# Odd mixer: the logarithms of the decays taken inside the input product

## The chip, the cores and the metric

The kernel runs on one core of one Trainium2 chip. The metric is the device time of one execution in microseconds, the median of several. A profile of one execution, taken by the hardware profiler, gives every instruction of every engine: TensorE (PE; its weight loads are PEld), VectorE (DVE), ScalarE (ACT), GpSimd (POOL) and SyncE (SP, which issues most of the DMAs).

## The reference, cut to what matters

The network is a chain of two blocks of two layers, 256 tokens and 256 context tokens of 1024 features, all in float32. Layer 1 of the first block has the "odd mixer", a gated linear recurrence with 8 heads of 128 and two directions:

```python
def hgrn2_gates(p_state, lb):
    v = p_state[..., :HG_VAL].reshape(b, n, HG_HEADS, HG_DV)
    f_raw = p_state[..., HG_VAL:].astype(jnp.float32).reshape(b, n, 2, HG_HEADS, HG_DK)
    f = lbh + (1.0 - lbh) * jax.nn.sigmoid(f_raw)
    return v, 1.0 - f, jnp.log(f)

def odd_mixer(hc, hl, w_in, lb, norm_g, w_out, rows, need_ctx):
    pl = to_col_major(hl, rows) @ w_in
    q_l = jax.nn.silu(pl[..., :HG_KEY])...
    v_l, k_l, lf_l = hgrn2_gates(pl[..., st0:], lb)
    ...
    # per direction: the context's scan gives the state, then the scan over the 256 tokens
    y_lat = from_col_major(hgrn2_readout(os_l[0] + os_l[1], pl[..., HG_KEY:st0], norm_g) @ w_out, rows)
```

So from one input product come q, g, v and the decay f (two directions), then k = 1 - f and log f, and the recurrence needs both. After the mixer come a mixture of 16 experts and the second block.

## The kernel before, in words

The kernel is a chain of stages. Each is one block in which the five engines run their own instruction lists, tied by semaphores; at its end the semaphores are cleared and all engines meet at a barrier (`stage`, L94 to L100). Nothing of a stage starts before all engines have left the one before.

Weights come through a ring of four areas: A and B (128x4096 floats, 2 MB each), C and D (128x2048, 1 MB each). `plan` (L150) lists what each area gets next; `Ring.load` (L77) issues the next transfer of an area once a given semaphore has reached a count. The last user of an area issues the load for the next stage, so a stage finds its first weights there.

The stages around the change, in order:

- `experts` (L1268), layer 0: 23 tiles, of which the last 7 are overflow tiles that may be unused. On SP, at the last tile, the elif at L1402 loads into A, B, C and D what comes next: A and B get the first two panels of the odd mixer's input weights, C and D the first down-projection weights of layer 1's experts. Then SP stores the last output rows (L1375), and once they have landed GpSimd gathers them back (L1427).
- `rms_norm` (L397) writes the normed activations H (128 x 8 x 512 floats).
- `odd_in` (L2254), the input product. 10 panels of 512 columns in HG_ORDER = (6, 7, 8, 9, 4, 5, 0, 1, 2, 3), each of 8 pieces p, through areas A and B in turn. A piece is split by ScalarE into a high part (`hi`, L2332, 128x512) and by VectorE into the rest (`lo`, L2354); three slots hold the pieces, so `hi(p)` waits until TensorE has used piece p - 3, and both engines work two pieces ahead. TensorE multiplies 12 times per piece (L1263 to L1265): with 512 columns for the first 6 panels, with 256 for the last 4. H is read only at the start, when it is split into x_high (L2334) and x_low (L2384). The first four panels are f: ScalarE takes them with a sigmoid (`take`, L2322, for panel n - 1 at piece 1 of panel n) into K, and VectorE makes f of them in 16 parts of 128x512 (`decay`, L2361 and L2363), during panels 1 to 4. Panels 4 and 5 are V (a copy of 128x2048, L2320), the last four are Q and G (Silu, L2316).
- `log_decay` (L2403), a stage of its own: ScalarE takes 4 logarithms of 128x2048 from K into LF (L2410), VectorE turns each row of K into 1 - f behind it (L2416). LF is 128 x 4 x 2048 floats, allocated for it.
- `recurrence` (L2418), 16 units (8 heads, 2 directions). For each, TensorE makes cumulative sums of LF and the transpose of K (`front`), ScalarE four exponentials (L2523 to L2531), GpSimd and VectorE products, TensorE scores, states and outputs. AM and S, small working tiles, lie in the second halves of H; the outputs go to the first halves of H.
- `head_norm_gate` (L2612), in place on the first halves of H.
- `out_projection` (L490), 8 pieces of 128x1024 from A and B, split by ScalarE (L549) and VectorE (L564); SP (L534) loads A after 4 pieces and B after 8.
- `rms_norm`, then `expert_pairs` (L1756), layer 1's experts, which starts from what A, B, C and D hold and issues 12 transfers for a second expert (L1881).

The same `recurrence` and `head_norm_gate` serve a mixer of the second block as well.

Of the kernel before, what the change touches and what calls it, by code (L numbers as in the profile page):

```python
# [14 lines left out]
P = 128  # L15
# [99 lines left out]
class Program:  # L115
# [374 lines left out]
    def out_projection(self, panels, kchunks, rhs, layer, tokens, permuted=False, scale=None):  # L490
# [18 lines left out]
        with ExitStack() as ctx:  # L509
# [4 lines left out]
            with stage(nc, "x_hi x_lo hi_done lo_done pieces_used added") as (block, s):  # L514
# [753 lines left out]
    def experts(self, layer, tokens):  # L1268
# [30 lines left out]
        with ExitStack() as ctx:  # L1299
# [60 lines left out]
            with stage(nc, names) as (block, s):  # L1360
# [4 lines left out]
                def _(sp):  # L1365
# [888 lines left out]
    def odd_in(self, Q, G, V, K):  # L2254
# [8 lines left out]
        with ExitStack() as ctx:  # L2263
# [11 lines left out]
            with stage(nc, "rows_in link exps xh_done xl_done hi_done lo_done used taken f_scaled f_done") as (block, s):  # L2275
# [49 lines left out]
                def _(act):  # L2325
# [7 lines left out]
                    for k in range(KD):  # L2333
                        nc.scalar.activation(xh[:, k, :], H[:, k, :], ACT.Copy).then_inc(s["xh_done"], 1)  # L2334
                        if k < 2:
                            hi(k)
                    for p in range(NP * KD):
                        n, k = divmod(p, KD)
                        if p + AHEAD < NP * KD:
                            hi(p + AHEAD)  # L2340
                        if (n, k) == (0, 4):
                            act.wait_ge(s["link"], 2)
                            nc.scalar.activation(rows[:], rows[:], ACT.Exp).then_inc(s["exps"], 1)
                        if k == 1 and n >= 1:
                            take(act, n - 1)
# [3 lines left out]
                def _(dve):  # L2349
# [37 lines left out]
                    for p in range(NP * KD):  # L2387
# [7 lines left out]
                        if 1 <= n <= 4 and k >= 4:  # L2395
                            if k == 4:
                                dve.wait_ge(s["taken"], n)
                            decay(n - 1, k - 4)
        for a in "AB":
            ring.used[a] += 5  # L2400
        ring.chunks += NP

    def log_decay(self, K, LF):  # L2403

        nc = self.nc
        with stage(nc, "ln_done k_done") as (block, s):
            @block.scalar
            def _(act):
                for t in range(NT):
                    nc.scalar.activation(LF[:, t, :], K[:, t, :], ACT.Ln).then_inc(s["ln_done"], 1)  # L2410

            @block.vector
            def _(dve):
                for t in range(NT):
                    dve.wait_ge(s["ln_done"], t + 1)
                    nc.vector.tensor_scalar(K[:, t, :], K[:, t, :], -1.0, 1.0, ALU.mult, ALU.add).then_inc(s["k_done"], 1)  # L2416

    def recurrence(self, units, lf, kt, kall, q, v, v2, mids, out, context):  # L2418
# [5 lines left out]
        nc, ps, H = self.nc, self.ps, self.H  # L2424
        N = len(units)
        nt = NT if context else 2
        with ExitStack() as ctx:
# [9 lines left out]
            AM = H[:, 4:6, SEQ:TT]  # L2437

            def S(b, n):
                return H[:, 2 * b + n // 2, SEQ + (n % 2) * P:SEQ + (n % 2 + 1) * P]  # L2440
# [171 lines left out]
    def head_norm_gate(self, O, pairs, scale, G):  # L2612

        nc, ps = self.nc, self.ps
        with ExitStack() as ctx:
# [3 lines left out]
            with stage(nc, "squared totals rooted inverted diag_made spread scaled gated") as (block, s):  # L2619
# [23 lines left out]
                def _(dve):  # L2643
# [6 lines left out]
                    for j in range(pairs):  # L2650
# [4 lines left out]
                        nc.vector.tensor_tensor(O(j), O(j), G(j), ALU.mult).then_inc(s["gated"], 1)  # L2655

    def odd_mixer(self):
        with ExitStack() as ctx:
# [15 lines left out]
            self.recurrence(units, lf=lambda u, t: LF[:, t, cols(u)], kt=lambda u, t: K[:, t, cols(u)],  # L2674
                            kall=lambda u: K[:, :, cols(u)], q=lambda u: Q[:, units[u][0], :],
                            v=lambda u, t: V[:, t, head(u)], v2=lambda u: V[:, 0:2, head(u)], mids=(31, 32),
                            out=lambda u: self.H[:, units[u][0], 0:SEQ], context=True)
            self.head_norm_gate(lambda j: self.H[:, 2 * j:2 * j + 2, 0:SEQ], 4, self.v("hg_g"), lambda j: G[:, 2 * j:2 * j + 2, :])
        self.out_projection("AB", KD, lambda k: self.H[:, k, 0:SEQ], 1, SEQ, permuted=True)
# [889 lines left out]
    def hybrid_mixer(self):  # L3569
        H = self.H  # L3570
        with ExitStack() as ctx:
# [14 lines left out]
                        v2=lambda u: GV[:, 0:2, u * P:(u + 1) * P], mids=(63, 0), out=lambda u: H[:, 4 + u, 0:SEQ], context=False)  # L3586
            self.recurrence(**spec)
            self.head_norm_gate(lambda j: H[:, 4 + 2 * j:6 + 2 * j, 0:SEQ], 2, self.v("gla_g"), lambda j: GR[:, 2 * j:2 * j + 2, :])
# [556 lines left out]
```

## Time and profile before

| what | value |
|---|---|
| median of 3 runs | 3020.09 us (3019.73 to 3020.34) |
| span of the profiled execution | 3020.4 us |
| mean granted TensorE clock | 0.935 of full |
| PE, DVE, ACT, POOL busy | 88%, 58%, 44%, 8% |

The profiled execution's own time is not listed beside its span. The span (first to last instruction) lies within 0.3 us of the median of the runs, so what lies around it is nothing to reckon with here. The page's busy shares are averages over many stages with different limits; for a change in one place the rows of that place decide.

### The profile page before, as it was taken

Reading aid. Unit: us, or ns where it says so; the run is one execution under the profiler, and the core shown is the slowest. Engines: PE = TensorE matmul, PEld = TensorE weight load, DVE = VectorE, ACT = ScalarE, POOL = GpSimd, SP = SyncE. Lnnn points to the kernel's source line nnn. Section 1 sums busy time; section 2 is a strip of 40 time slices with the busy share of each in tenths; the row PEclk is TensorE's granted clock in tenths of the full one; section 3 lists DMA queues with packets and bytes.
Section 4 is the critical chain, followed back from the end, with each engine's and each line's share of the span. In section 5 each row is a group of like instructions: output and inputs, shape, how many; then the busy total and the mean of one; then the engine's idle time right before and its main releaser. Section 6 shows DMA issues by size and latency. Waiting matters only on the chain. (4 is left out here: it accounts for less than half of the span.)

```text
span 3020.4 us, 37400 instructions
## 1 busy us (share of the span) xinstructions
PE 2671.5 (88%) x14137; PEld 2060.2 (68%) x14137; DVE 1758.4 (58%) x2721; ACT 1318.6 (44%) x2053; POOL 253.6 (8%) x234
## 2 busy tenths in 40 slices
PE   6999886959999968978689987989799899788998
PEld 4666565847888856878633336878678788787786
DVE  3799878448999956446410005536555555557554
ACT  2323264227888844342310005435444444436443
POOL 1000046000111010015000000002100000110000
PEclk8999988979999978989789998999899999988999
DMA  6555500229997142230379994433145454420442
GB/s 271 206 213 217 201 1 1 104 89 341 413 413 280 50 167 78 104 112 1 130 291 410 411 342 179 173 137 141 49 161 189 148 198 176 149 109 9 187 181 77
DMA packets 94498, 536.84 MB, mean 178 GB/s; under 512 B 10864, under 2 KB 12272, under 8 KB 70640
## 3 DMA queue, kind: packets, MB, share of 16 engines
q1 hardware_dynamic: 87408, 509.45, 44.8%
q0 software_dynamic: 6768, 24.64, 2.2%
q8 instruction: 114, 1.87, 0.3%
q14 instruction: 64, 0.52, 0.1%
q10 hardware_dynamic: 144, 0.35, 0.0%
HBM read 599.94 MB, written 22.54 MB: 206 GB/s over the span
## 5 line engine op out<-in xcount | busy, mean ns | idle before, releaser
L1263 PE MATMUL ps<-w_hi,x_hi 128*128 128x512 f32 x1136 | 454.9, 400 | 14.7 <-DVE w_lo L2776 8.2
L1264 PE MATMUL ps<-w_lo,x_hi 128*128 128x512 f32 x1136 | 448.0, 394 | 0.0
L1265 PE MATMUL ps<-w_hi,x_lo 128*128 128x512 f32 x1136 | 447.9, 394 | 0.0
L1263 PEld LDWEIGHTS ps<-w_hi,x_hi 128*128 128x128 f32 x1136 | 216.8, 191 | 60.0 <-DVE w_lo L2776 8.7
L1265 PEld LDWEIGHTS ps<-w_hi,x_lo 128*128 128x128 f32 x1136 | 216.7, 191 | 46.9
L1264 PEld LDWEIGHTS ps<-w_lo,x_hi 128*128 128x128 f32 x1136 | 217.0, 191 | 43.7
L1263 PE MATMUL ps<-x_hi,w_hi 128*128 128x512 f32 (+1 forms) x512 | 204.7, 400 | 24.9 <-DVE x_lo L571 15.9
L1263 PE MATMUL ps<-w_hi,hidden_hi 128*128 128x512 f32 x536 | 210.8, 393 | 7.8 <-DVE hidden_lo L2943 6.0
L1265 PE MATMUL ps<-w_hi,hidden_lo 128*128 128x512 f32 x536 | 209.1, 390 | 0.0
L1264 PE MATMUL ps<-w_lo,hidden_hi 128*128 128x512 f32 x536 | 208.7, 389 | 0.0
L1264 PE MATMUL ps<-x_lo,w_hi 128*128 128x512 f32 (+1 forms) x512 | 197.8, 386 | 0.0
L1265 PE MATMUL ps<-x_hi,w_lo 128*128 128x512 f32 (+1 forms) x512 | 197.4, 386 | 0.0
L2938 DVE TENSOR_TENSOR w_lo<-weights_A,w_hi 128x1024 fp32r<-128x1024 f32 x96 | 117.6, 1225 | 111.6 <-ACT w_hi L2893 111.6
L2893 ACT ACTIVATE w_hi<-weights_A 128x1024 fp32r<-128x1024 f32 x96 | 101.9, 1062 | 154.2 <-PE ps L1265 107.1
L2037 PE MATMUL ps<-second_weights,x_turned 128*64 128x512 f32 x384 | 168.7, 598 | 0.0
L802 DVE SCALAR_TENSOR_TENSOR normed<-u,vectors,normed 128x512 f32<-128x512 f32 x240 | 165.1, 778 | 0.0
L1263 PEld LDWEIGHTS ps<-x_hi,w_hi 128*128 128x128 f32 x512 | 98.8, 193 | 77.6 <-issue 26.6
L2938 DVE TENSOR_TENSOR w_lo<-weights_B,w_hi 128x1024 fp32r<-128x1024 f32 x80 | 97.3, 1225 | 82.3 <-ACT w_hi L2893 82.3
L1616 DVE TENSOR_TENSOR w_lo<-weights_A,w_hi 128x1024 fp32r<-128x1024 f32 x92 | 112.1, 1221 | 17.8 <-ACT w_hi L1545 16.1
L1263 PEld LDWEIGHTS ps<-w_hi,hidden_hi 128*128 128x128 f32 x536 | 100.6, 188 | 28.8 <-issue 8.8
L2893 ACT ACTIVATE w_hi<-weights_B 128x1024 fp32r<-128x1024 f32 x80 | 84.1, 1061 | 79.5 <-PE ps L1265 79.5
L1263 PE MATMUL ps<-w_pieces,x_high 128*128 128x512 f32 (+1 forms) x272 | 100.7, 370 | 16.2 <-DVE w_pieces L2354 11.5
(696 smaller groups left out, 5775.8 us busy)
## 6 DMA issues: line engine op xcount, KB each, us to landing
weights_A<-in_moe_gate SPq DMA_DIRECT2D x132, 512.0 KB
weights_B<-in_moe_up SPq DMA_DIRECT2D x132, 512.0 KB
weights_A<-in_ffn_gu SPq DMA_DIRECT2D x24, 2048.0 KB, 7.8
weights_B<-in_ffn_gu SPq DMA_DIRECT2D x20, 2048.0 KB, 7.9
weights_C<-in_moe_down SPq DMA_DIRECT2D x66, 512.0 KB
weights_D<-in_moe_down SPq DMA_DIRECT2D x66, 512.0 KB
weights_C<-in_ffn_down SPq DMA_DIRECT2D x24, 1024.0 KB, 6.8
second_weights<-in_moe_gate SPq DMA_DIRECT2D x44, 512.0 KB
```

The source lines that it names most:

```text
L802: nc.vector.scalar_tensor_tensor(out=out, in0=windows(c, j), scalar=self.v("cf_w", KD * j + c), in1=out, op0=ALU.mult, op1=ALU.add).then_i ...
L1263: nc.tensor.matmul(out, w_hi, x_hi, start=first, stop=False)
L1264: nc.tensor.matmul(out, w_hi, x_lo, start=False, stop=False)
L1265: return nc.tensor.matmul(out, w_lo, x_hi, start=False, stop=last)
L1616: V.tensor_tensor(wl[:, n % SLOTS, :], raw(kind, j), wh[:, n % SLOTS, :].bitcast(F32), ALU.subtract).then_inc(s["lo_done"], 1)
L2037: last = nc.tensor.matmul(ps[half, GB if kind == "G" else UB, :], xT[:, i % 2, k, half], raw(h, kind, j)[:, cols], start=(k == 0), stop=(k ...
L2893: nc.scalar.activation(wh[:, m % SLOTS, :], raw(kind, b, j), ACT.Copy).then_inc(s["hi_done"], 1)
L2938: V.tensor_tensor(wl[:, m % SLOTS, :], raw(kind, b, j), wh[:, m % SLOTS, :].bitcast(F32), ALU.subtract).then_inc(s["lo_done"], 1)
```

## The change

It removes the stage `log_decay`. In `odd_in`, ScalarE takes 16 logarithms of 128x512, one with each piece of the sixth and seventh panel (p = 40 to 55), behind that piece's `hi(p + 2)`; VectorE makes 1 - f of the same part two pieces later, behind its `lo(p + 2)`. The logarithms of the forward direction go to H (free once x_low is made), those of the backward direction to C and D. So C and D are no longer loaded at the end of layer 0's experts, but at the start of the odd mixer's out-projection, ahead of A and B on SP. The outputs of the recurrence and its working tiles get tiles of their own, where the separate LF was, and the last product of `head_norm_gate` writes to H.

```diff
-    def out_projection(self, panels, kchunks, rhs, layer, tokens, permuted=False, scale=None):
+    def out_projection(self, panels, kchunks, rhs, layer, tokens, permuted=False, scale=None, late=""):
...
                 def _(sp):
+                    for area in late:
+                        ring.load(sp, area, None)
                     for i, area in enumerate(panels):
                         ring.load(sp, area, per * parts * (i + 1), s["lo_done"])
...
-                        elif (kind, j) in (("G", 3), ("U", 3), ("D", 1), ("D", 3)):
-                            area = {("G", 3): "A", ("U", 3): "B", ("D", 1): "C", ("D", 3): "D"}[kind, j]
-                            ring.load(sp, area, n + 1, s["lo_done"])
+                        elif (kind, j) in (("G", 3), ("U", 3)):
+                            ring.load(sp, {"G": "A", "U": "B"}[kind], n + 1, s["lo_done"])
...
+                    def log(q):
+
+                        i, t = divmod(q, NT)
+                        if q == 0:
+                            act.wait_ge(s["xl_done"], KD)
+                        act.wait_ge(s["f_done"], q + 1)
+                        nc.scalar.activation(LF(i // 2, t)[:, (i % 2) * 512:(i % 2 + 1) * 512], K[:, t, i * 512:(i + 1) * 512],
+                                             ACT.Ln).then_inc(s["ln_done"], 1)
                     for p in range(NP * KD):
                         n, k = divmod(p, KD)
                         if p + AHEAD < NP * KD:
                             hi(p + AHEAD)
+                        if 5 * KD <= p < 7 * KD:
+                            log(p - 5 * KD)
...
                             decay(n - 1, k - 4)
+                        if 5 * KD + 2 <= p < 7 * KD + 2:
+                            i, t = divmod(p - 5 * KD - 2, NT)
+                            rest = K[:, t, i * 512:(i + 1) * 512]
+                            dve.wait_ge(s["ln_done"], p - 5 * KD - 1)
+                            nc.vector.tensor_scalar(rest, rest, -1.0, 1.0, ALU.mult, ALU.add).then_inc(s["k_done"], 1)
...
-    def log_decay(self, K, LF):
-
-        nc = self.nc
-        with stage(nc, "ln_done k_done") as (block, s):
...
-            AM = H[:, 4:6, SEQ:TT]
+            AM = scratch[:, 4:6, :]
...
-                        nc.vector.tensor_tensor(O(j), O(j), G(j), ALU.mult).then_inc(s["gated"], 1)
+                        nc.vector.tensor_tensor(out(j), O(j), G(j), ALU.mult).then_inc(s["gated"], 1)
...
-            self.odd_in(Q, G, V, K)
-            LF = self.sb(ctx, "log_f", [P, NT, 2 * D])
-            self.log_decay(K, LF)
+            forward = self.H[:].rearrange("p k t -> p (k t)").rearrange("p (t d) -> p t d", d=D)
+
+            def LF(d, t):
+
+                return forward[:, t, :] if d == 0 else self.ring.buf["CD"[t // 2]][:, (t % 2) * D:(t % 2 + 1) * D]
+            self.odd_in(Q, G, V, K, LF)
+            O = self.sb(ctx, "head_outputs", [P, 8, SEQ])
+            scratch = self.sb(ctx, "states_and_scores", [P, 6, SEQ])
...
-        self.out_projection("AB", KD, lambda k: self.H[:, k, 0:SEQ], 1, SEQ, permuted=True)
+        self.out_projection("AB", KD, lambda k: self.H[:, k, 0:SEQ], 1, SEQ, permuted=True, late="CD")
```

## Rows read from the trace of the kernel before

**Rows 1.** The head of the page: the span.
```profile
span 3020.4 us, 37400 instructions
```
**Rows 2.** Timeline around the log stage: start us, us, engine, line, operation, xcount, idle before.
```profile
1323.40 1.02 ACT L2316 ACTIVATE g<-ps 128x1024 f32<-128x1024 f32 x1 [3.69 <-PE ps L1265]
1325.14 1.28 ACT L2410 ACT_TABLE_LOAD   x1 [0.72 <-PEq L100]
1326.44 7.31 ACT L2410 ACTIVATE log_f<-k 128x2048 f32<-128x2048 f32 x4
...
1333.78 1.23 DVE L2416 TENSOR_SCALAR k<-k 128x2048 f32<-128x2048 f32 x1 [0.57 <-ACT log_f L2410]
1335.94 1.28 ACT L2523 ACT_TABLE_LOAD   x1 [2.19 <-PEq L100]
...
1335.98 1.19 PE L2453 MATMUL ps<-constants,log_f 128*128 128x128 f32 x4 [12.62 <-PEq L100]
```
**Rows 3.** Busy time by window: PE, PEld, DVE, ACT, POOL, clock, DMA share, GB/s.
```profile
1285.00:1300.00 15.00, 15.00 (x125) 14.81 (x124) 7.19 (x11) 8.40 (x12) 0.00 (x0) 1.00 0.51 166
```
**Rows 4.** Waits in the input product, 1125 to 1325 us: total, times, longest.
```profile
ACT w_pieces L2332 <- PE ps L1265: 103.9, 69, 2.2
```
**Rows 5.** Timeline of ScalarE in the input product, late panels.
```profile
1268.92 0.63 ACT L2332 ACTIVATE w_pieces<-weights_B 128x512 fp32r<-128x512 f32 x1 [2.09 <-PE ps L1265]
...
1279.05 1.86 ACT L2320 ACTIVATE v<-ps 128x2048 f32<-128x2048 f32 x1
...
1290.04 0.63 ACT L2332 ACTIVATE w_pieces<-weights_B 128x512 fp32r<-128x512 f32 x1 [0.81 <-PE ps L1265]
...
1292.90 1.14 ACT L2332 ACTIVATE w_pieces<-weights_B 128x512 fp32r<-128x512 f32 x2
...
1296.04 0.63 ACT L2332 ACTIVATE w_pieces<-weights_B 128x512 fp32r<-128x512 f32 x1 [1.06 <-PE ps L1265]
```
**Rows 6.** Timeline of ScalarE where another stage takes a logarithm of 128x512.
```profile
2078.59 0.63 ACT L3427 ACTIVATE gla_mag<-gla_mag 128x512 f32<-128x512 f32 x1
2079.13 1.02 ACT L3391 ACTIVATE w_pieces<-weights_B 128x256 fp32r<-128x256 f32 x3
```
**Rows 7.** VectorE groups by shape, 1130 to 1337 us: count, busy, mean ns.
```profile
L2416 DVE TENSOR_SCALAR k<-k 128x2048 f32<-128x2048 f32 x4 | 4.9, 1228 | 9.7 <-ACT log_f L2410 9.7
...
L2381 DVE TENSOR_SCALAR lb_rows<-lb_rows 128x1024 f32<-128x1024 f32 x1 | 0.7, 686 | 0.0
```
**Rows 8.** Windows (columns as in 3) at the start of the recurrence.
```profile
1335.60:1339.00 3.40, 3.02 (x14) 3.05 (x15) 1.33 (x3) 1.28 (x1) 1.83 (x2) 0.50 0.01 2
1339.00:1342.40 3.40, 1.53 (x13) 1.32 (x13) 1.41 (x3) 1.51 (x4) 2.17 (x3) 1.00 0.00 0
1342.40:1345.80 3.40, 3.40 (x15) 3.04 (x14) 1.61 (x6) 0.00 (x0) 1.24 (x2) 0.50 0.01 2
```
**Rows 9.** ScalarE's last exponential of the first unit and of the last two of 16.
```profile
1340.36 0.41 ACT L2531 ACTIVATE exp_gcum<-gcum 128x256 f32<-128x256 f32 x1
...
1421.92 0.40 ACT L2531 ACTIVATE exp_gcum<-gcum 128x256 f32<-128x256 f32 x1
1427.61 0.40 ACT L2531 ACTIVATE exp_gcum<-gcum 128x256 f32<-128x256 f32 x1
```
**Rows 10.** DMA issues of 1040 to 1500 us: xcount, KB each, us to landing.
```profile
weights_C<-in_moe_down SPq DMA_DIRECT2D x1, 1024.0 KB, 6.7
```
**Rows 11.** Timelines of SP and POOL at the end of layer 0's experts.
```profile
1084.11 0.34 SPq L84 DMA_DIRECT2D weights_C<-in_moe_down  x1
...
1099.43 0.99 POOL L1427 DMA_INDIRECT tile_rows<-y_slots,two_rows_int  x1 [67.65 <-DMA y_slots<-tile_out]
```
**Rows 12.** Timelines of ACT and SP, from the out-projection to layer 1's experts.
```profile
1452.70 1.06 ACT L549 ACTIVATE w_hi<-weights_A 128x1024 fp32r<-128x1024 f32 x1 [9.96 <-PEq L100]
...
1461.13 0.33 SPq L84 DMA_DIRECT2D weights_A<-in_moe_gate  x1
...
1495.04 1.87 SPq L1881 DMA_DIRECT2D second_weights<-in_moe_gate  x4
```

More of the change, by code:

```diff
@@ L2252, with odd_in @@
     HG_ORDER = (6, 7, 8, 9, 4, 5, 0, 1, 2, 3)
-    def odd_in(self, Q, G, V, K):
+    def odd_in(self, Q, G, V, K, LF):
         nc, ring, ps, H = self.nc, self.ring, self.ps, self.H
@@ L2274, in banks @@
                 return slice(4 * (i % 2), 4 * (i % 2) + 4)
-            with stage(nc, "rows_in link exps xh_done xl_done hi_done lo_done used taken f_scaled f_done") as (block, s):
+            with stage(nc, "rows_in link exps xh_done xl_done hi_done lo_done used taken f_scaled f_done ln_done k_done") as (block, s):
                 @block.sync
@@ L2401, in odd_in, with recurrence @@
         ring.chunks += NP
-    def log_decay(self, K, LF):
-        nc = self.nc
-        with stage(nc, "ln_done k_done") as (block, s):
[L2407 to L2424, printed above, removed]
+    def recurrence(self, units, lf, kt, kall, q, v, v2, mids, out, context, scratch):
+        nc, ps = self.nc, self.ps
         N = len(units)
@@ L2435, in recurrence @@
             VH = self.sb(ctx, "v_halves", [P, 2, 2, 2, P])
-            AM = H[:, 4:6, SEQ:TT]
+            AM = scratch[:, 4:6, :]
             def S(b, n):
-                return H[:, 2 * b + n // 2, SEQ + (n % 2) * P:SEQ + (n % 2 + 1) * P]
+                return scratch[:, 2 * b + n // 2, (n % 2) * P:(n % 2 + 1) * P]
             GC, KX, KT, ATT, CS, O, S0 = range(7)
@@ L2610, in _, with head_norm_gate @@
                         take_outputs(u)
-    def head_norm_gate(self, O, pairs, scale, G):
+    def head_norm_gate(self, O, pairs, scale, G, out):
         nc, ps = self.nc, self.ps
@@ L2673, in head @@
                 return slice(units[u][0] * P, (units[u][0] + 1) * P)
-            self.recurrence(units, lf=lambda u, t: LF[:, t, cols(u)], kt=lambda u, t: K[:, t, cols(u)],
+            self.recurrence(units, lf=lambda u, t: LF(units[u][1], t)[:, head(u)], kt=lambda u, t: K[:, t, cols(u)],
                             kall=lambda u: K[:, :, cols(u)], q=lambda u: Q[:, units[u][0], :],
                             v=lambda u, t: V[:, t, head(u)], v2=lambda u: V[:, 0:2, head(u)], mids=(31, 32),
-                            out=lambda u: self.H[:, units[u][0], 0:SEQ], context=True)
-            self.head_norm_gate(lambda j: self.H[:, 2 * j:2 * j + 2, 0:SEQ], 4, self.v("hg_g"), lambda j: G[:, 2 * j:2 * j + 2, :])
-        self.out_projection("AB", KD, lambda k: self.H[:, k, 0:SEQ], 1, SEQ, permuted=True)
+                            out=lambda u: O[:, units[u][0], :], context=True, scratch=scratch[:])
+            self.head_norm_gate(lambda j: O[:, 2 * j:2 * j + 2, :], 4, self.v("hg_g"), lambda j: G[:, 2 * j:2 * j + 2, :],
+                                lambda j: self.H[:, 2 * j:2 * j + 2, 0:SEQ])
+        self.out_projection("AB", KD, lambda k: self.H[:, k, 0:SEQ], 1, SEQ, permuted=True, late="CD")
     def norm_turned(self, gain):
@@ L3585, in hybrid_mixer @@
                         q=lambda u: GQ[:, u, :], v=lambda u, t: GV[:, t, u * P:(u + 1) * P],
-                        v2=lambda u: GV[:, 0:2, u * P:(u + 1) * P], mids=(63, 0), out=lambda u: H[:, 4 + u, 0:SEQ], context=False)
+                        v2=lambda u: GV[:, 0:2, u * P:(u + 1) * P], mids=(63, 0), out=lambda u: H[:, 4 + u, 0:SEQ], context=False,
+                        scratch=H[:, 0:6, SEQ:TT])
             self.recurrence(**spec)
-            self.head_norm_gate(lambda j: H[:, 4 + 2 * j:6 + 2 * j, 0:SEQ], 2, self.v("gla_g"), lambda j: GR[:, 2 * j:2 * j + 2, :])
+            outputs = lambda j: H[:, 4 + 2 * j:6 + 2 * j, 0:SEQ]
+            self.head_norm_gate(outputs, 2, self.v("gla_g"), lambda j: GR[:, 2 * j:2 * j + 2, :], outputs)
             self.attention(4, 1, lambda c, a: Q[:, 2 * c + a, :], lambda c, a: K[:, 2 * c + a:2 * c + a + 1, :],
```

## The prediction

> **What bounds the kernel now.** The page's head gives the span, 3020.4 us [rows 1]; nothing in it says which stage limits, so I read stage by stage. First the timeline around the log stage [rows 2]. The last work of the input product is ScalarE's take of G, which ends at 1323.40 + 1.02 = 1324.42. Then comes a chain with nothing beside it: 0.72 us of barrier, a table load of 1.28, four logarithms in 7.31, VectorE's last complement, which ends at 1333.78 + 1.23 = 1335.01. The first product of the recurrence starts at 1335.98, and its row says that TensorE was idle for 12.62 us and was released by the queue (the barrier), not by data. So this stage lies wholly on the path that sets the end: no other engine works and no transfer is waited for.
>
> Then the stage that is to take this work. In a window of its narrow panels TensorE is busy 15.00 of 15.00 us with 125 matmuls [rows 3], so 0.12 us each and 12 x 0.12 = 1.44 us a piece; ScalarE is busy 8.40 of the 15, VectorE 7.19. The table of waits shows who waits for whom: ScalarE waited for TensorE 69 times, 103.9 us in all [rows 4]. TensorE bounds this stage, and ScalarE and VectorE have room. How much, the timeline of ScalarE tells [rows 5]: in a wide panel 2.09 us idle ahead of a split of 0.63 (2.72 a piece), in a narrow one 0.81 ahead of 0.63 (1.44 a piece).
>
> **The change, part by part.**
>
> *The stage goes.* From ScalarE's end at 1324.42 to the stage's own end at 1335.01 are 10.59 us [rows 2]. The barrier and the start of the recurrence behind it (0.97 us) are paid after the input product instead: TensorE's pause should go from 12.62 to about 2.0 us. Term: **-10.6 us**.
>
> *Logarithms in the wide panel* (p = 40 to 47). One of 128x512 takes 0.63 us in the one row that has this shape, and the next instruction starts 0.54 behind it [rows 6]. Eight of them, one per piece, go into idle times of 2.09. The first also brings a table load, 1.28; the piece then wants 0.63 + 1.28 + 0.63 = 2.54 of its 2.72. With the take of V at p = 41 (1.86, the form of [rows 5]) ScalarE is late by some 1 us for one piece, while it works two pieces ahead: a split that is due when TensorE leaves a piece is needed only two pieces later, 5.4 us, and wants 0.63 + 0.69 with VectorE's part. Term: 0.
>
> *Logarithms in the narrow panel* (p = 48 to 55). Here a piece is 1.44 us and split plus logarithm want about 1.1 to 1.26, eight times; the take of V (1.86) falls in as well, at p = 49. In all 8 x 1.1 + 1.8 = 10.6 of 8 x 1.44 = 11.5 us: it fits, but the split behind the take is late. The nearest rows are those of the first take of Q, where a table load and a Silu lay between two splits: the splits started at 1290.04 and 1292.90, 2.86 apart instead of 1.44. What it cost TensorE shows four splits on, where ScalarE waited 1.06 instead of 0.81, 0.25 us [rows 5]. In the change a logarithm and the take of V lie between two splits: 0.54 + 0.54 + 1.8 = 2.9 us. So the same price, once. Lower bound 0 (the near miss at 2.86 may be the table load's), upper bound: if each of the 8 pieces missed by that 0.25, 2.0 us. The row says one miss is made up within three pieces, and here with a logarithm in each perhaps five. Term: **+0.3**.
>
> *Complements on VectorE.* 1228 ns for 2048 columns and 686 for 1024 [rows 7] make some 415 ns for 512. Per narrow piece 0.69 + 0.42 = 1.11 of 1.44. It waits for a logarithm issued two pieces before, which lies ahead of the split that VectorE has just had, so this wait is already over when it is reached. Behind it on VectorE is the next `lo`, for which TensorE waits; it has 0.3 us of room. Term: 0, hidden by TensorE's matmuls; without that cover it would be 16 x 0.42 = 6.6 us.
>
> *Table loads.* Before: sigmoid, Silu, logarithm, exponential; after: sigmoid, logarithm, Silu, exponential, as many. That of the recurrence (1335.94 to 1337.22, [rows 2]) lay beside TensorE's first sums and does so again. Term: 0.
>
> *C and D.* At the end of layer 0's experts two issues of 0.34 us go from SP [rows 11]. C landed 6.7 us after its issue [rows 10], at 1090.8, D a few us later, and GpSimd's gathers, which do set the path there, started at 1099.43, released by the last store of output rows. That store could go only when the last tile was made, so what is removed ahead of it frees nothing. At the out-projection two issues of 0.33 are put ahead of A on SP. The stage begins at about 1452.7 [rows 12]; 2 MB at 6.7 us per single MB are in by about 1461 (1466 if the two did not overlap at all), A's issue was at 1461.13, and the experts' own transfers start at 1495.04. In between SP and the DMA engines have over 20 us without a load. Bounds: 0, and 5 us if A and B and all behind them were pushed back by C's and D's transfer. I take 0, because the gap before 1495 swallows even that.
>
> *Tiles.* The recurrence's outputs, AM and S in other places have the same shapes, and the stage's instructions are the same. Term: 0, below and above by what no row shows; 0.3 either way.
>
> *Clock.* The recurrence began at the lower level of TensorE's clock, 1.2 GHz, with TensorE busy 3.02 of 3.40 us; it rose at 1339.0, fell again at 1342.4 after a stretch in which TensorE was busy 1.53 of 3.40, and rose for good at 1345.8 [rows 8]. What that cost: from the first unit's last exponential to the sixteenth's are 87.25 us for 15 units, of which the last took 5.69 [rows 9]; 15 x 5.69 = 85.35, so 1.9 us went there; and at 2.4 GHz the 3.02 us before could be half, 1.5. With a pause of 2.0 instead of 12.62 us the clock may not fall. Bounds: nothing, and -3.4. The start of the recurrence is as thin as before, though, and the second fall came from just such a stretch of half-idle TensorE, so I take a small part. Term: **-0.4**.
>
> Sum: -10.6 + 0.3 - 0.4 = **-10.7**. The profiled execution would go from 3020.4 to 3009.7; its span stands 0.3 above the median of the runs, so the median should go from 3020.09 to **3009.3 us**.
>
> **The rivals.**
>
> *The clock holds through the start of the recurrence.* For it: the pause shrinks to a sixth. Against it: the second fall in [rows 8], with pauses of under 2 us only. Then -3.4 in place of -0.4: 3006.3; more likely one of the two cold stretches goes, 3007.7. The Trainium skill, TensorE: Matmul & The Clock Gate, section "Why this matters for your kernels", speaks for this rival: it asks only that long idle gaps between bursts of matmuls be avoided, and by it alone the sum would be the 3006.3 of this case; the trace agrees for the long pause and disagrees for the second fall.
>
> *The narrow panel misses often.* Splits, logarithms and the take leave ScalarE about 0.9 us of spare time in the whole panel. If a wait between them costs 0.1 us more each than I reckon, the backlog from the take lasts through the panel and each piece is late: +2.0 instead of +0.3, and up to 4 if it hits the first Q take as well: 3011 to 3013.
>
> *C and D disturb.* +5 us on the experts' first weights would give 3014.3. Against it: the gap of over 20 us.
>
> *ScalarE becomes the bound of the input product: slower.* The place is p = 40 to 55, the mechanism a table switch between each logarithm and the next split. If the copies of `hi` needed another table than the logarithm, each of 16 pieces would carry two loads, 2 x 1.28. A narrow piece would want 0.54 + 0.54 + 2.56 = 3.6 us instead of 1.44, a wide one 3.6 instead of 2.72: 8 x 2.2 + 8 x 0.9 + 1.8 = 27 us, less the two pieces of lead, so +25 against -10.6: 3034. It decides the sign once a logarithm costs ScalarE about 1.7 us in these panels instead of 0.54. Against it: in [rows 6] a copy follows a logarithm at 0.54 us, with no load between. The Trainium skill, ScalarE: Activation LUTs, section "Table sets: the hidden batching unit", says that cheap functions such as copy are in every set; the trace agrees.
>
> *It does not do what it says:* the stage boundary is released by something that is late in both, say the load into B. Against it: the first product reads only LF and constants, and the idle time ends with the barrier. Then 3018 to 3020.
>
> **How the numbers follow.** About 0.2%, 6.0 us, is what a measurement of this kernel can tell from no change, so "faster" means under 3014.1. Forecast (3008.3 to 3010.5) 0.66; the clock holds, wholly or half, 0.17; narrow panel 0.10; C and D 0.03; slower 0.02; no effect 0.02. The range takes in the unknown of the clock down to 3006.9 and of the narrow panel up to 3011.8. Faster: 0.66 + 0.17 + 0.10 + half of 0.03 and a little more = 0.95; within 0.2%: 0.03; slower 0.02.
>
> **What would show it.** No row of a logarithm stage; 16 logarithms of 128x512 at about 0.63 us between the splits, one table load before the first and none between; TensorE's pause ahead of the recurrence about 2.0 us. One missed piece behind the take of V, seen as 0.2 to 0.3 us of extra wait, none in the wide panel. The recurrence's 15 intervals together 85.3 to 87.3 us, with the clock's levels beside them. C and D issued at the start of the out-projection and landed before or about when A is issued, the first gather of layer 1's experts as far behind that stage's start as before. I am wrong if the input product itself grows by more than 1 us, or if the saving at the boundary is given back in layer 1's experts, where the DMA queues are full.

## The result, and the profile after

Medians of ten executions each: 3018.63 us before (3010.86 to 3020.92), 3006.16 us after (3002.93 to 3011.96). The ratio is 0.9959, with a 95% interval of 0.9951 to 0.9967: 12.5 us less (by the interval, 10.0 to 14.8), where 10.7 were forecast. The forecast's ratio, 3009.3 / 3020.09 = 0.9964, lies inside the interval. The median itself, 3006.16, lies 0.7 us under the lower end of the range, 3006.9.

The profiled execution spans this (head of the page):

```profile
span 3006.2 us, 37401 instructions
```

That is 14.2 us less than [rows 1]. The timeline around the place where the stage was (start, length, engine, line, operation, idle before) shows where most of it went:

```profile
1318.93 1.02 ACT L2317 ACTIVATE g<-ps 128x1024 f32<-128x1024 f32 x1 [3.69 <-PE ps L1267]
1320.70 1.28 ACT L2524 ACT_TABLE_LOAD   x1 [0.75 <-PEq L100]
...
1320.74 0.68 PE L2454 MATMUL ps<-constants,normed 128*128 128x128 f32 x4 [1.85 <-PEq L100]
```

The take of G is followed by one barrier, and TensorE starts its first sums 1.81 us after the take began. Against [rows 2] the four logarithms with their table load, the last complement and one barrier are gone from this place, and the idle time in brackets went from 12.62 to 1.85: 10.77 us, on the path.

The timeline of ScalarE in the input product shows where the logarithms are now, at line 2344:

```profile
1250.66 0.63 ACT L2333 ACTIVATE w_pieces<-weights_B 128x512 fp32r<-128x512 f32 x1 [2.09 <-PE ps L1267]
1251.31 1.28 ACT L2344 ACT_TABLE_LOAD   x1
1252.61 0.63 ACT L2344 ACTIVATE normed<-k 128x512 f32<-128x512 f32 x1
...
1269.70 0.63 ACT L2333 ACTIVATE w_pieces<-weights_A 128x512 fp32r<-128x512 f32 x1 [1.51 <-PE ps L1267]
...
1273.86 0.63 ACT L2333 ACTIVATE w_pieces<-weights_A 128x512 fp32r<-128x512 f32 x1 [0.28 <-PE ps L1267]
1274.39 0.62 ACT L2344 ACTIVATE weights_C<-k 128x512 f32<-128x512 f32 x1
1274.91 1.86 ACT L2321 ACTIVATE v<-ps 128x2048 f32<-128x2048 f32 x1
1276.67 0.62 ACT L2333 ACTIVATE w_pieces<-weights_A 128x512 fp32r<-128x512 f32 x1
1277.19 0.62 ACT L2344 ACTIVATE weights_D<-k 128x512 f32<-128x512 f32 x1
...
1281.31 0.63 ACT L2333 ACTIVATE w_pieces<-weights_B 128x512 fp32r<-128x512 f32 x1 [0.34 <-PE ps L1267]
```

At TensorE's wide pace the wait of 2.09 ahead of a split has become 1.51, at its narrow pace 0.81 has become 0.28: a logarithm eats 0.5 to 0.6 us of idle time. Behind the take of V (1274.91) four splits have no idle time ahead of them, until the wait is back at 1281.31. One table load stands before the first logarithm and none between. The next lines give the groups by shape between 1125 and 1330 us (count, then busy time and mean ns), and the second fence ScalarE's wait for TensorE (total, times, longest):

```profile
L2414 DVE TENSOR_SCALAR k<-k 128x512 f32<-128x512 f32 x16 | 6.7, 420 | 0.0
...
L2344 ACT ACTIVATE normed<-k 128x512 f32<-128x512 f32 x8 | 4.9, 618 | 0.0
```

```profile
ACT w_pieces L2333 <- PE ps L1267: 95.3, 65, 2.2
```

The wait shrank from 103.9 [rows 4] to 95.3, so the logarithms were paid for mostly from it. TensorE paid next to nothing: from the second issue of in_hg_in into A to that of in_hg_out into B it took 157.93 us before and 158.12 after, 0.19 more.

At the out-projection SP issues C and D first, and the table of DMA issues (count, KB, us to landing) says how soon they were in:

```profile
1437.49 0.33 SPq L84 DMA_DIRECT2D weights_C<-in_moe_down  x1
1437.87 0.42 SPq L84 DMA_DIRECT2D weights_D<-in_moe_down  x1
...
1445.94 0.33 SPq L84 DMA_DIRECT2D weights_A<-in_moe_gate  x1
...
1479.91 2.15 SPq L1882 DMA_DIRECT2D second_weights<-in_moe_gate  x4
```

```profile
weights_C<-in_moe_down SPq DMA_DIRECT2D x1, 1024.0 KB, 5.0
weights_D<-in_moe_down SPq DMA_DIRECT2D x1, 1024.0 KB, 7.8
```

D landed at 1437.87 + 7.8 = 1445.7, before A was issued. From A's issue to the experts' own transfers were 33.91 us in [rows 12] and are 33.97 here; the first gather of layer 1's experts came 24.16 us behind those transfers' issue before, 24.08 after.

Last the clock at the start of the recurrence (columns as in [rows 3]; the sixth value without a count is the granted clock):

```profile
1321.80:1328.20 6.40, 4.74 (x21) 4.18 (x21) 2.13 (x5) 1.70 (x5) 4.27 (x5) 0.50 0.14 60
1328.20:1335.00 6.80, 6.27 (x49) 5.93 (x48) 4.21 (x12) 1.63 (x4) 3.21 (x4) 0.99 0.01 2
```

Here it fell to 1.2 GHz within 1 us of the recurrence's first product and stayed there through the 6.4 us of the first window. From the start of the first product to the start of the sixteenth unit's last exponential the recurrence took 91.63 us before ([rows 2] to [rows 9]) and 90.83 after. Before, the clock had fallen long before the recurrence began, about 2 us into TensorE's pause:

```profile
1324.00:1325.00 1.00, 0.00 (x0) 0.00 (x0) 0.00 (x0) 0.42 (x1) 0.00 (x0) 1.00 1.11 475
1325.00:1326.00 1.00, 0.00 (x0) 0.00 (x0) 0.00 (x0) 0.85 (x1) 0.00 (x0) 0.67 0.95 410
1326.00:1327.00 1.00, 0.00 (x0) 0.00 (x0) 0.00 (x0) 0.99 (x2) 0.00 (x0) 0.50 0.95 410
```

So of the 14.2 us between the two spans the changed part holds -10.77 + 0.19 - 0.80 = -11.4. The rest is scatter. It arises ahead of any changed code: the first load of the even mixer is issued at 24.46 us where the trace of before has 27.63, and by 540 us the trace of after leads by 6.8. A few us further on, at 32 us, every other trace of this document, with either kernel, leads the first trace of before by 2.6 to 3.9. Some of that lead is given back in pieces of 0.8 to 1.7 us, one of them at the end of layer 0's experts, where the first gather started 5.04 us behind SP's last store of rows instead of 3.34; over the runs further down this interval takes anything from 3.0 to 5.4, with the change and without.

### The profile page after: what moved, and what is told of

Same layout as the page of the kernel before. It is cut to its first block and busy times, and to the rows that moved or that the text cites. A ratio compares the mean times of both kernels' runs of the same rounds, so it can differ in the third digit from the quotient of the medians.

```text
span 3006.2 us, 37401 instructions
## 1 busy us (share of the span) xinstructions
PE 2666.2 (89%) x14137; PEld 2056.4 (68%) x14137; DVE 1758.3 (58%) x2733; ACT 1318.9 (44%) x2065; POOL 253.4 (8%) x234
```

## Experiments

The intervals measured in every trace are these: the input product as above; TensorE's idle time ahead of the recurrence; the recurrence from its first product to the first unit's last exponential and on to the sixteenth's, all from start to start. In us, from one profiled execution each (the four kernels with spare products follow in the text):

```
                 input product   idle   first product to    first to      sum
                                        first exponential   sixteenth
before               157.93     12.62        4.38             87.25      91.63
after                158.12      1.85        3.79             87.04      90.83
before, again        157.92     12.61        4.47             85.68      90.15
after, again         158.13      1.85        2.94             85.66      88.60
after, a third time  158.12      1.85        2.94             85.70      88.64
C and D late         157.92     12.37        4.47             85.72      90.19
C and D late, again  157.92     12.37        4.48             85.69      90.17
stage kept           157.93     12.77        4.32             87.29      91.61
wide panel only      157.92      1.85        3.86             88.57      92.43
logarithms twice     159.75      2.03        3.14             87.67      90.81
```

**C and D late.** The kernel before, with only the loads of C and D moved.

```diff
+                    for area in late:
+                        ring.load(sp, area, None)
...
-                        elif (kind, j) in (("G", 3), ("U", 3), ("D", 1), ("D", 3)):
-                            area = {("G", 3): "A", ("U", 3): "B", ("D", 1): "C", ("D", 3): "D"}[kind, j]
-                            ring.load(sp, area, n + 1, s["lo_done"])
+                        elif (kind, j) in (("G", 3), ("U", 3)):
+                            ring.load(sp, {"G": "A", "U": "B"}[kind], n + 1, s["lo_done"])
...
+        self.out_projection("AB", KD, lambda k: self.H[:, k, 0:SEQ], 1, SEQ, permuted=True, late="CD")
```

> The kernel before with one part of the change: C and D are loaded at the start of the odd mixer's out-projection instead of at the end of layer 0's experts. Logarithm stage, LF and all tiles stay. Theory A (the whole gain is the stage that went, and what lies beyond it in the two traces is scatter between executions): 0 us, ratio 1.0000 within its interval; the first gather at the end of layer 0's experts starts as far behind the issue of the last pair of output stores as in other executions, and A's issue in the out-projection stays 8.4 us behind that stage's first split. Theory B (the move itself gives something, since the last output rows are stored without 2 MB ahead of them): -1 to -2 us, ratio 0.9995 or less. My rival of a disturbance: up to +5 us, seen as a later A.

Ratio 0.9994 (0.9985 to 1.0003), 3019.65 us beside 3020.59. A repeat gave 0.9998 (0.9988 to 1.0008), 3018.53 beside 3019.01.

> The later loads of C and D alone once more, since one set gave 0.9994 with an interval of 0.0009 either way. Theory A: 1.0000, and both sets together hold no change. Theory B (the move gives 1 to 2 us): 0.9994 again.

No change is shown in either set. In both traces A was issued 8.43 us behind the out-projection's first split, as in the kernel before, with C and D issued ahead of it.

**Stage kept.** The changed kernel with its tiles and its late C and D, but the logarithms and complements in a stage of their own again: eight logarithms of 128x1024 and four complements of 128x2048.

```diff
-                        if 5 * KD <= p < 7 * KD:
-                            log(p - 5 * KD)
...
+    def log_decay(self, K, LF):
+        with stage(self.nc, "ln_done k_done") as (block, s):
...
+                for t in range(NT):
+                    for d in range(2):
+                        nc.scalar.activation(LF(d, t), K[:, t, d * D:(d + 1) * D], ACT.Ln).then_inc(s["ln_done"], 1)
...
```

> The changed kernel with the logarithms (8 of 128x1024) and the complements taken out of the input product and put back into a stage of their own. Late C and D, logarithms in H, C and D, and the new tiles stay. Theory A: back to the kernel before, 0 to +1 us (eight logarithms of 1024 columns cost some 0.8 us more than four of 2048), ratio 1.0000 to 1.0003; TensorE's pause ahead of the recurrence 12.6 to 13.5 us. Theory C (the new places of outputs, states and scores give part of the gain): 1 to 2 us faster than before, with a recurrence whose units take less than 5.69 us or a shorter head norm.

Ratio 1.0004 (0.9995 to 1.0013). Its timeline has the old chain back:

```profile
1322.08 1.02 ACT L2317 ACTIVATE g<-ps 128x1024 f32<-128x1024 f32 x1 [3.69 <-PE ps L1267]
1323.85 1.28 ACT L2420 ACT_TABLE_LOAD   x1 [0.75 <-PEq L100]
...
1334.81 1.19 PE L2463 MATMUL ps<-constants,normed 128*128 128x128 f32 x4 [12.77 <-PEq L100]
```

With the stage boundary back the whole gain is gone, so the tiles' new places and C and D hold none of it that this ratio could show (its interval is 0.0009, some 3 us, either way). The four sums take 1.19 us where they take 0.68 in the changed kernel: the clock is at its lower level behind the long pause.

**Wide panel only.** Two logarithms per piece in the sixth panel, none in the seventh.

```diff
-                        if 5 * KD <= p < 7 * KD:
-                            log(p - 5 * KD)
+                        if 5 * KD <= p < 6 * KD:
+                            log(2 * (p - 5 * KD))
+                            log(2 * (p - 5 * KD) + 1)
...
```

VectorE's complements move in the same way, two per piece.

> The changed kernel with two logarithms and two complements per piece in the sixth, wide panel only (p = 40 to 47), none in the narrow one. By my sum a wide piece wants 0.54 + 2 x 0.54 = 1.6 us of ScalarE out of 2.72, so nothing is late there, and what the narrow panel cost in the changed kernel goes: the stretch from a split at the end of the wide panel to the last take loses 0.2 us. Against the kernel before -11 to -12 us like the change. The rival (the narrow panel misses often) would have it 1 to 2 us faster than the change.

Ratio 0.9962 (0.9948 to 0.9976), 3010.44 us. The input product is at 157.92, so the 0.2 us of the change came from the narrow panel. By the ratio the two placements can't be told apart.

**Logarithms twice.** Each logarithm once more into a spare tile, right ahead of the real one. The spare results are used by nothing. The edit also makes each logarithm wait for all 16 parts of f, which are made by the end of the fifth panel, and for the spare one four before it.

```diff
-                        act.wait_ge(s["f_done"], q + 1)
+                        act.wait_ge(s["f_done"], 16)
+                        if q >= 4:
+                            act.wait_ge(s["dup"], q - 3)
+                        nc.scalar.activation(rows[:, q % 4 // 2, (q % 2) * 512:(q % 2 + 1) * 512],
+                                             K[:, t, i * 512:(i + 1) * 512], ACT.Ln).then_inc(s["dup"], 1)
                         nc.scalar.activation(LF(i // 2, t)[:, (i % 2) * 512:(i % 2 + 1) * 512], K[:, t, i * 512:(i + 1) * 512],
                                              ACT.Ln).then_inc(s["ln_done"], 1)
```

> The changed kernel with every logarithm taken twice, the first time into a spare tile (the rows of the bounds, which are free by then). It doubles the suspected load of ScalarE. Wide panel: 0.54 + 1.08 = 1.6 of 2.72 us, nothing late. Narrow panel: 1.6 per piece against 1.44 of TensorE and the take of V on top, 8 x 1.6 + 1.8 = 14.6 against 11.5: less the 1.4 us that ScalarE is ahead, TensorE loses 1.5 to 2.5 us. So the input product is 1.5 to 2.5 us longer than in the changed kernel, and the total is -9 to -10 us against before. If ScalarE had room left, 0; if the changed kernel already ran at ScalarE's limit there, +4 us (8 x 0.54).

The input product grew to 159.75, by 1.63 over the change. ScalarE's timeline behind the take of V shows why:

```profile
1276.18 1.86 ACT L2321 ACTIVATE v<-ps 128x2048 f32<-128x2048 f32 x1
1277.94 0.61 ACT L2333 ACTIVATE w_pieces<-weights_A 128x512 fp32r<-128x512 f32 x1
1278.45 0.62 ACT L2346 ACTIVATE lb_rows<-k 128x512 f32<-128x512 f32 x1
1278.97 0.62 ACT L2348 ACTIVATE weights_D<-k 128x512 f32<-128x512 f32 x1
1279.49 0.62 ACT L2333 ACTIVATE w_pieces<-weights_A 128x512 fp32r<-128x512 f32 x1
```

Splits start 1.55 us apart, with no wait between: with two logarithms ScalarE sets the pace, where TensorE needs 1.44 us a piece. TensorE's own waits say the same (total, times, longest):

```profile
PE ps L1265 <- DVE w_pieces L2369: 0.8, 2, 0.6
...
PEld ps L1265 <- DVE w_pieces L2369: 1.2, 2, 0.8
```

So the narrow panel has room for one logarithm a piece and not for two; with the take of V on top the change uses nearly all of it. Against the kernel before the ratio was 0.9970 (0.9957 to 0.9982), 3012.26 us. The clock fell in this trace too: behind a pause of 2.03 us it was at 1.2 GHz from 1325 to 1331 us, and the recurrence took 90.81.

**Both kernels again,** unchanged, to see how far one execution and one set of runs stand for the kernel.

> The kernel before, unchanged, measured against itself: it sets how far the level of the median moves between sets of runs. Expected ratio 1.0000, interval about 0.0009 either way (2.7 us). If the medians of the two sets differ by 1 to 2 us, the level at which the change was measured (3018.63 instead of the 3020.09 shown) is scatter.

> The changed kernel, unchanged, measured again. Theory A (the stage is the whole gain): its ratio to before lies near 0.9964, -10.7 us, or with the clock's part as the trace shows it (0.8 instead of 0.4) and the narrow panel's 0.2, near 0.9962, -11.4 us; the stretch from the last take of G to the last unit's last exponential is again 11.4 to 11.8 us shorter than in the kernel before. A rival with another source of 1 to 2 us: 0.9955 to 0.9959.

> The changed kernel once more, since its two sets gave 0.9959 and 0.9970. If the stage is the whole gain, the truth is 10.8 us for the pause less 0.2 for the narrow panel, 0.9965, with the clock's scatter of some 3 us an execution on top, and the third set falls between the two; the median lies 10 to 12 us under that of before in the same set, wherever that is. If another source of 1 to 2 us were there, 0.9960 or less again.

Before against itself: 1.0001 (0.9992 to 1.001), 3021.21 us beside 3020.75. The change: 0.9970 (0.9959 to 0.9981), 3009.68 us, and 0.9967 (0.9954 to 0.9979), 3006.11 us. The same kernel thus had medians of 3006.1 and 3009.7 in different sets, and the kernel before had 3018.63 to 3021.21 in six. In the last two traces of the change the clock behaved otherwise than in the first. The timelines of TensorE and ScalarE in the first of these repeats:

```profile
1323.77 0.68 PE L2454 MATMUL ps<-constants,normed 128*128 128x128 f32 x4 [1.85 <-PEq L100]
...
1326.71 0.40 ACT L2532 ACTIVATE exp_gcum<-gcum 128x256 f32<-128x256 f32 x1
...
1412.37 0.40 ACT L2532 ACTIVATE exp_gcum<-gcum 128x256 f32<-128x256 f32 x1
```

and its windows:

```profile
1321.00:1324.00 3.00, 1.15 (x10) 0.98 (x9) 0.09 (x1) 1.29 (x2) 0.14 (x1) 1.00 0.88 366
1324.00:1332.00 8.00, 6.13 (x51) 5.75 (x50) 4.89 (x13) 3.12 (x6) 5.10 (x6) 1.00 0.21 91
```

The pause is the same 1.85, but the granted clock stays at 2.4 GHz, and the recurrence takes 88.60 us. The repeat of before shows something the first trace of before did not: the clock is low when the recurrence begins, as in [rows 8], but the second fall of [rows 8] does not come. It is in two of the five traces with the long pause (before and stage kept, 91.63 and 91.61 us) and absent from the other three (90.15 to 90.19).

**Warm stage, warm nine.** The kernel before, with 18 or 9 spare products of 128x512 on TensorE during the log stage, whose results nothing reads.

```diff
+            @block.tensor
+            def _(pe):
+                for i in range(18):
+                    nc.tensor.matmul(self.ps[:, 7, :], self.c("ones"), V[:, 0, 0:512], start=True, stop=True)
...
```

> The kernel before with 18 spare products of 128x512 on TensorE beside the logarithms, in the logarithm stage (into a bank that nobody reads). The stage keeps its length of 10.6 us, only TensorE no longer pauses for 12.6. It measures the clock's part by itself. Bounds as in the prediction: 0 to -3.4 us. From the two traces, where 0.8 us came back with the pause gone: -0.8; if the granted clock stays at 2.4 GHz to the first unit's scores and beyond, up to -3.4, first products to last exponential 88.2 instead of 91.6 us.

> The kernel before with 9 spare products beside the logarithms instead of 18 (which took 17.4 us and so made the stage 6.8 us longer). Nine take 8 to 9 us and fit in the stage, whose length stays at 10.6. Theory (the clock holds or falls by execution in kernels whose work is the same, and costs 0 to 3.0 us where it falls): first products to last exponential 88.6 us, as in all traces with the clock at 2.4 GHz throughout, against 90.2 to 91.6 in the kernels before: -1.5 to -3.0 us in this profile, ratio 0.9990 to 0.9995. If the clock's part is nothing, ratio 1.0000.

The premise of the first, a stage of unchanged length, failed:

```profile
1323.78 17.38 PE L2410 MATMUL ps<-v,constants 128*128 128x512 f32 x36 [1.82 <-PEq L100]
...
1342.11 0.68 PE L2458 MATMUL ps<-constants,log_f 128*128 128x128 f32 x4 [0.95 <-PEq L100]
```

The 18 products took 17.38 us, and from the start of the take of G to the recurrence's first product it was 20.11 us instead of 12.58, 7.5 more (not 6.8, as the expectation for nine has it); ratio 1.0007 (0.9997 to 1.0017). But the recurrence behind them took 88.63 us, at 2.4 GHz throughout. Nine fit into the stage:

```profile
1324.35 9.66 PE L2410 MATMUL ps<-v,constants 128*128 128x512 f32 x18 [1.82 <-PEq L100]
1335.16 0.68 PE L2458 MATMUL ps<-constants,log_f 128*128 128x128 f32 x4 [1.14 <-PEq L100]
```

From the take of G to the first product are 12.59 us, as before, and the recurrence took 88.63 (its last exponential starts at 1423.79). The ratio is 0.9986 (0.9977 to 0.9996), 3017.97 beside 3020.62: 4.2 us less, 1.2 to 6.9 by the interval. So by the traces the lower clock at the start of the recurrence costs the kernel before 1.5 to 3.0 us, and it comes with TensorE's long pause: with TensorE at work in it, and with every logarithm still in the stage, the cost is gone.

The spare products did not keep the clock up, though; they brought it back in time. Windows of the run with 18 (columns as in [rows 3]):

```profile
1323.00:1327.00 4.00, 3.22 (x4) 1.36 (x5) 0.02 (x1) 3.27 (x4) 0.00 (x0) 0.62 0.66 283
1327.00:1340.00 13.00, 13.00 (x31) 5.79 (x30) 4.89 (x4) 5.35 (x3) 0.00 (x0) 0.99 0.00 0
```

Behind the pause of 1.82 us the clock fell about as the spare products began, and rose near 1327.4, while they ran. With nine it was the same: 0.50 from 1325 to 1328 us, 1.00 from 1329 on and through the recurrence.

**Filled, wide filled.** The changed kernel (and that with the wide panel only) with spare products: 2 (1) behind the last piece and 4 (2) between the recurrence's first sums and its first scores. The condition `context` keeps them out of the second block's mixer, which uses the same recurrence.

```diff
+                    pe.wait_ge(s["taken"], NP - 1)
+                    for _ in range(2):
+                        nc.tensor.matmul(ps[:, 0, :], self.c("ones"), self.cst[:, 0:512], start=True, stop=True)
...
                     front(0)
+                    if context:
+                        for _ in range(4):
+                            nc.tensor.matmul(ps[:, 7, :], self.c("ones"), self.cst[:, 0:512], start=True, stop=True)
```

> The changed kernel with spare products of 128x512 in TensorE's pauses: two at the end of the input product, beside the last take, and four between the first unit's sums and its scores (all into banks that nobody reads). In the changed kernel the clock fell at about 1321.8 us, 1 us into the recurrence, and rose at 1328.2. If the pauses make it fall, it stays up now and the first products to the last exponential take 88.5 to 89.5 instead of 90.8 us: -1.3 to -2.3 us against the change, the fastest of all. If it is the level of work that does it and not the pauses, or the spare products delay the scores, 0 to +1.

> A version that may beat both: the changed kernel with all logarithms in the wide panel, one spare product at the end of the input product (behind the last piece, beside the last take) and two between the first unit's sums and its scores, where TensorE pauses for 1.9 us. Expected: 0.2 us less in the input product, as in the run with the wide panel alone; the pause ahead of the recurrence 1.0 instead of 1.85 us and no product late; first products to last exponential 88.6 us with the clock at 2.4 GHz, against 88.6 to 92.4 in the traces of the changed kernels. Sum against the changed kernel -0.2 and -2.0 on average, so 13 us under before, ratio 0.9957. If the fall of the clock does not come from these pauses, only the 0.2: ratio 0.9963.

In both the clock stayed at 2.4 GHz throughout, the pause being 0.78 us in the first and 0.99 in the second. In the first the gain was lost to the spare products themselves, and the recurrence took 89.92 us, as its timelines of TensorE and GpSimd show:

```profile
1324.86 3.60 PE L2516 MATMUL ps<-constants 128*128 128x512 f32 x8
...
1325.82 0.93 POOL L2551 TENSOR_TENSOR q_rel<-q_rel,q 128x256 f32<-128x256 f32 x1 [0.90 <-ACT q_rel L2536]
...
1328.30 0.61 PE L2484 MATMUL ps<-q_rel,k_rel 128*128 128x128 f32 x4
```

The first scores need q_rel, ready at 1325.82 + 0.93 = 1326.75, and start at 1328.30, behind spare work. With half as many in the second the recurrence took 88.61. Ratios: 0.9971 (0.9960 to 0.9981) for the first and 0.9955 (0.9942 to 0.9968), 3008.72 beside 3020.62, for the second. That is the lowest ratio of all; its interval covers that of the change, so no gain over the change is shown.

## Why the prediction was right, and where it missed

*The stage goes* (forecast -10.6, pause about 2.0): the pause went from 12.62 to 1.85, -10.77, the same in all three traces of the change, and with the stage kept in the changed kernel nothing was gained. Shown.

*Logarithms* (forecast 0 in the wide panel, +0.3 in the narrow): +0.19 to +0.20 in three traces, all of it from the narrow panel, since with that left alone it is 0. The backlog of the take was made up within the five pieces that were reckoned (1276.67 to 1281.31), but the extra wait of 0.2 to 0.3 us that I named as its sign isn't there: TensorE's waits show no piece that came late, and the 0.2 us are known from the length of the product alone. The rival in which the narrow panel misses often is out by a tenth of its price, and doubling the logarithms showed how near it was: with 0.5 us more a piece ScalarE bounds the panel. The rival in which tables are loaded in turn is out: one load before the first logarithm, none between. The Trainium skill, ScalarE: Activation LUTs, section "Table sets: the hidden batching unit", has copy in every set; the trace agrees, with 16 logarithms between copies and one load.

*Complements* (415 ns each, hidden): 420 ns, 6.7 us in all, none of it in the length of the product.

*C and D* (0): neither test shows a change, by ratio or by A's place in its stage. The first D landed at 1445.7 with A issued at 1445.94, so the margin on A was nearly nothing; it did not matter, since A and B are not wanted until the experts begin.

*Clock* (forecast -0.4, bounds 0 and -3.4). This is the mis-sized term. I read one execution as the kernel. In the trace that I read, the recurrence took 91.63 us, in four further traces with the long pause 90.15 to 91.61; with the change it took 90.83, 88.60 and 88.64, with the wide panel only 92.43, with the logarithms twice 90.81. At 2.4 GHz throughout and with nothing in its way it takes 88.6. So behind a pause of 1.85 to 2.03 us the clock costs anything from 0 to 3.8 us, one execution unlike the next, while behind the long pause it always cost 1.5 to 3.0, a little less than the bound of 3.4. My argument against the rival was the second fall in [rows 8], at a start as thin as before. That fall is in two of the five traces with the long pause, and the thin start let the clock fall in three executions (the first of the change, the wide panel only, the logarithms twice) and not in the two repeats of the change. The mean of the three traces of the change, 89.36, is 1.4 below the 90.75 of the five traces with the pause, so nearer -1.4 than -0.4; three draws from such a spread don't settle it. The Trainium skill, TensorE: Matmul & The Clock Gate, section "Why this matters for your kernels", asks that long idle gaps between bursts of matmuls be avoided. The two repeats of the change agree, holding 2.4 GHz over 1.85 us of pause; the first trace disagrees, falling to 1.2 behind the same pause, and so do the two variants.

*The step that failed* is the last of the sum: "its span stands 0.3 above the median of the runs, so the median should go from 3020.09 to 3009.3". The base in it was wrong. The 3020.09 came from three runs; with seven more the median was 3018.63, and that of the seven alone is 3017.10. Six sets of the same kernel gave 3018.63, 3020.59, 3020.75, 3021.21, 3020.62 and 3019.01, with single executions 7 to 14 us apart within a set. (Against the seven alone the change is 10.9 us less; which executions were taken side by side isn't on record.) My range held the unknowns of the change and nothing for the level on which it was set. With a base of 3018.63 the same -10.7 gives 3007.9, inside the range, and the measured 3006.16 lies within the range moved down by the same 1.46; the remaining 1.8 us are within what the ratio leaves open, and the clock's term, -0.4 where the traces have -1.4 in the mean, goes the same way.

The 0.3 was misread as well, though it moved the forecast by little (3020.09 - 10.7 is 3009.4). A run's time is not its span: it is 1.8 us more in the kernel before (3018.1 for a span of 3016.3 in the first run with C and D late) and 2.06 in the kernel after (3008.26 for 3006.2). So the trace that I read belonged to a run of some 3022.2, above its median by 2.1 and not by 0.3. And some 0.25 us of what the span gains in the change doesn't reach the time.

The three sets of the change have ratios of 0.9959, 0.9970 and 0.9967, in the mean 0.9965, or -10.5 us. The intervals of the traces give -10.77 + 0.19 - 1.4 = -12.0, less the 0.25; the 1.2 us between the two are within the interval of a single set, some 3 us either way, and were not followed up.

What stays open: where the 2 us of level come from. The chip is known for each set but the first: chip 12 gave 3020.59 and 3020.62, chip 9 3020.75 and 3021.21, chip 11 3019.01. So the level may belong to the chip, and not to chance from set to set; nothing here tests that. In the traces compared above the differences arise in the first 30 us and between 350 and 540 us, in code that no kernel here alters.

## What to carry to other kernels

Work in a stage with nothing beside it can be moved, piece by piece, into the idle time of its engine in a stage that another engine bounds; that takes the length of the stage off the path, and costs little until the engine's own work per piece comes near the bound (here 0.2 us in all with 1.1 of 1.44 us a piece, 1.8 with 1.55). Forecast such a change as a difference, and when it must be given as a time, put the scatter of the base into the range: how many runs stand behind the median, and how far sets of them lie apart. A part of the path that depends on the granted clock is read from several executions, never from one.

## What the runs showed of the hardware

After a pause of 1.85 us on TensorE, and the same instructions before and after it, the granted clock stayed at 2.4 GHz in two executions of the change and fell to 1.2 GHz in the third, within 1 us of work beginning again. The kernel with the wide panel only had its fall at the same place, and kept the lower clock longer:

```profile
1324.00:1335.00 11.00, 9.34 (x42) 8.61 (x43) 4.98 (x12) 2.72 (x5) 5.25 (x6) 0.53 0.18 75
```

Its first product was at 1323.96. With the logarithms twice (pause 2.03) the clock fell too, and with spare products in the old stage it fell behind 1.82 us of pause in both kernels, with 18 and with 9. That makes five falls in seven executions behind a pause of 1.82 to 2.03 us; what decides in a given execution was not settled. Behind the pause of over 12 us the clock was low in all five traces when the recurrence began. With pauses of 0.78 and 0.99 us and spare work on both sides it did not fall (one execution each).

The cost between the best and the worst of the changed kernels without spare work is 92.43 - 88.60 = 3.8 us in a stretch of some 90. Where spare products filled the old stage the clock was back at 2.4 GHz less than 4 us after its fall, before the recurrence needed it, and the recurrence took 88.63 us in both.
